# Dummy products ahead of the first projection, and the order of the last FFN products, in a fused two-block kernel

**Profile.** One profiled execution on the slowest core, in us unless ns is written; L12 is line 12 of the kernel. 1 busy time (PEld: TensorE's weight loads), 2 busy tenths in 40 slices (PEclk: granted clock), 3 DMA queues, 4 the chain that ended last, 5 costly groups with the idle time before them and its releaser, 6 DMA issues.

```text
span 955.5 us, 13593 instructions
## 1 busy us (share of the span) xinstructions
PE 927.5 (97%) x5393; PEld 711.2 (74%) x5393; DVE 601.5 (63%) x853; ACT 426.0 (45%) x629; POOL 86.5 (9%) x76
## 2 busy tenths in 40 slices
PE   7999999999999999999999999999999999999995
PEld 7998788888999999998899977678786343444332
DVE  4668778788767777766889946555756233423334
ACT  5545863674554434435734446674335121212112
POOL 6001000000000000000000045453100000000000
PEclk8999999999999999999999999999999999999999
DMA  9845788745677778756586772315796999999993
GB/s 332 283 147 178 262 310 297 270 136 194 203 254 274 263 269 293 264 205 209 186 315 206 262 264 90 126 50 206 269 380 252 391 420 420 419 420 420 420 418 128
DMA packets 80181, 255.73 MB, mean 268 GB/s; under 512 B 4587, under 2 KB 8402, under 8 KB 66674
## 3 DMA queue, kind: packets, MB, share of 16 engines
q1 hardware_dynamic: 77792, 249.72, 70.4%
q0 software_dynamic: 1760, 4.82, 1.7%
q10 hardware_dynamic: 562, 0.27, 0.1%
HBM read 253.75 MB, written 1.05 MB: 267 GB/s over the span
## 4 chain that ended last, share of the span: by engine, by line
PE 72%; DVE 12%; DMA 9%; ACT 4%; issue 2%; POOL 1%; SPq 0%; DVEq 0%; ACTq 0%
PE gemm_ps L1303 10%; PE gemm_ps L837 6%; PE gemm_ps L841 6%; PE gemm_ps L843 6%; PE gemm_ps L842 6%; PE gemm_ps L839 6%; PE gemm_ps L838 6%; PE gemm_ps L1349 5%; DVE w_lo L493 4%; DMA arena<-in_w_exp_up_dram 3%; DMA ring<-in_w_in_dram 2%; PE mix_ps L837 2%; PE mix_ps L838 2%; PE mix_ps L839 2%; PE mix_ps L1123 2%
## 5 line engine op out<-in xcount | busy, mean ns | idle before, releaser
L487 ACT ACTIVATE w_hi<-ring 128x1024 fp32r<-128x1024 f32 (+2 forms) x222 | 226.2, 1035 | 227.9 <-PE gemm_ps L843 80.0
L493 DVE TENSOR_TENSOR w_lo<-ring,w_hi 128x1024 fp32r<-128x1024 f32 (+2 forms) x202 | 235.9, 1190 | 99.2 <-ACT w_hi L487 98.1
L841 PE MATMUL gemm_ps<-acts,w_hi 128*128 128x256 f32 x640 | 183.4, 287 | 4.7 <-DVE acts L2043 2.9
L843 PE MATMUL gemm_ps<-acts,w_lo 128*128 128x256 f32 x640 | 182.3, 285 | 0.0
L842 PE MATMUL gemm_ps<-acts,w_hi 128*128 128x256 f32 x640 | 182.3, 285 | 0.0
L837 PE MATMUL gemm_ps<-w_hi,acts 128*128 128x512 f32 (+2 forms) x448 | 174.3, 389 | 3.9 <-DVE w_lo L493 2.9
L839 PE MATMUL gemm_ps<-w_hi,acts 128*128 128x512 f32 (+2 forms) x448 | 169.7, 379 | 0.0
L838 PE MATMUL gemm_ps<-w_lo,acts 128*128 128x512 f32 (+2 forms) x448 | 169.3, 378 | 0.0
L841 PEld LDWEIGHTS gemm_ps<-acts,w_hi 128*128 128x128 f32 x640 | 124.1, 194 | 6.0 <-DVE acts L2043 3.2
L842 PEld LDWEIGHTS gemm_ps<-acts,w_hi 128*128 128x128 f32 x640 | 124.1, 194 | 0.3
L843 PEld LDWEIGHTS gemm_ps<-acts,w_lo 128*128 128x128 f32 x640 | 124.0, 194 | 0.0
(11 more groups left out here) (384 smaller groups left out, 1289.6 us busy)
## 6 DMA issues: line engine op xcount, KB each, us to landing
ring<-in_w_in_dram SPq DMA_DIRECT2D x56, 1024.0 KB, 6.0
ring<-in_w_mod_dram SPq DMA_DIRECT2D x32, 1024.0 KB, 5.3
late_ring<-in_w_exp_down_dram SPq DMA_DIRECT2D x22, 1024.0 KB, 18.2
ring<-in_w_ffn_in_dram SPq DMA_DIRECT2D x20, 1024.0 KB, 7.2
late_ring<-in_w_exp_up_dram SPq DMA_DIRECT2D x18, 1024.0 KB, 12.4
late_ring<-in_w_exp_gate_dram SPq DMA_DIRECT2D x16, 1024.0 KB, 15.0
ring<-in_w_ffn_out_dram SPq DMA_DIRECT2D x11, 1024.0 KB, 5.9
ring<-in_w_exp_gate_dram SPq DMA_DIRECT2D x10, 1024.0 KB, 15.7
```

The source lines that it names most:

```text
L487: nc.scalar.activation(part(w_hi, u), raw_unit(u), ACT.Copy).then_inc(hi_made, 1)
L493: eng.tensor_tensor(part(w_lo, u), raw_unit(u), part(w_hi, u), ALU.subtract).then_inc(lo_made[unit["maker"]], 1)
L841: mm(dst, wh, xh, start=a_, stop=False, skip_group_check=True)
L843: last = mm(dst, wl, xh, start=False, stop=b_, skip_group_check=True)
```

**Starting point.**

| | us |
|---|---|
| median of 3 runs | 959.05 (958.66 to 960.36) |
| span of the profiled execution | 955.5 |
| TensorE busy | 927.5 (97%) |
| TensorE weight loads (beside products) | 711.2 (74%) |
| VectorE busy | 601.5 (63%) |
| ScalarE busy | 426.0 (45%) |
| GpSimd busy | 86.5 (9%) |
| DMA | 255.73 MB, mean 268 GB/s |

**Computes.**

```python
xn = rms_norm(x, norm_mix_g)
proj = xn @ w_in                       # first product of the kernel
h = x + mixer(proj, ...) @ w_out
t = rms_norm(h, norm_ffn_g)
g, u = split(t @ w_ffn_in)             # gate and up, 2816 columns each
x2 = h + (silu(g) * u) @ w_ffn_out     # down
h_c = modulate(rms_norm(ctx, norm1_g), csh1, csc1)
k_c, v_c = h_c @ w_k, h_c @ w_v        # context's keys and values
h_l = modulate(rms_norm(x2, norm1_g), sh1, sc1)
q, k, v, f, ga, gf = h_l @ w_in_2      # then attention, Fourier branch, experts
```

**Patch.** Five more dummy products (two passes each, as before) stand on TensorE behind the turning of the first rows. ScalarE and VectorE make the first two of the eight column tiles of the normalised rows ahead of the first weight unit instead of behind it. Context's columns, made ahead of the FFN, are kept in float32 (`TF_C`) through the FFN, and split again from there for the values; the second turning, its scaling and its bank steps go, and the SiLU buffer moves to make room. The last group's up product, and its weight chunk, move ahead of the fifth group's down product; in VectorE's program the low halves of that down product's first two units now follow the last `hidden`, and in ScalarE's the split of context's columns precedes the rest of that down product's high halves.

```diff
--- before
+++ after
@@ -105,6 +105,7 @@
 PARTNER = [(lane + 16) % 32 for lane in range(32)]
 FIRST_TABLES = TABLE_AT["ones"][0]
 FIRST_CLOCK = 8
+LATER_CLOCK = 5
 
 
 ROWS = {}
...
@@ -164,11 +165,13 @@
 
     out.append(ffn("ffn_g", 0))
     for i in range(FFN_GROUPS):
-        out.append(ffn("ffn_u", i))
-        out += next_mods(i < FFN_MODS[0])
-        if i + 1 < FFN_GROUPS:
+        if i < FFN_GROUPS - 1:
+            out.append(ffn("ffn_u", i))
+            out += next_mods(i < FFN_MODS[0])
             out.append(ffn("ffn_g", i + 1))
-        out += next_mods(i < FFN_MODS[1])
+            out += next_mods(i < FFN_MODS[1])
+        if i == FFN_GROUPS - 2:
+            out.append(ffn("ffn_u", i + 1))
         out.append(ffn("ffn_o", i))
         out += next_mods(i < FFN_MODS[2])
     out += [("vc", cols(w_in2, V_OFF + COL * i)) for i in range(2)]
...
@@ -340,8 +343,8 @@
         JUNK = at(14872, D)
         TMP = at(14872, TT, COL)
         TF = at(0, KT, SEQ)
-        SILU = at(9472, 2, 4, SEQ)
-        TF_C, TF_C2 = at(8200, KT, SEQ), at(16384, KT, SEQ)
+        SILU = at(16384, 2, 4, SEQ)
+        TF_C = at(8200, KT, SEQ)
 
         def sg(c, t):
             return at(c * 1024 + t * COL if c < 6 else (17944, 16408)[c - 6] + t * COL, COL)
...
@@ -495,7 +498,7 @@
 
         step = {}
         n_steps = 0
-        for name, n in (("in", 6), ("gate", 8), ("branch", 8), ("kc0", 1), ("out1", 2), ("kc1", 1), ("ffn", 12), ("ctx2", 2), ("vc", 2), ("q", 2), ("f", 1), ("k", 2), ("v", 2), ("g2", 4),
+        for name, n in (("in", 6), ("gate", 8), ("branch", 8), ("kc0", 1), ("out1", 2), ("kc1", 1), ("ffn", 12), ("vc", 2), ("q", 2), ("f", 1), ("k", 2), ("v", 2), ("g2", 4),
                         ("y", 4), ("out2", 2), ("mod_g2", 2)):
             step[name] = n_steps
             n_steps += n
...
@@ -879,11 +880,16 @@
             pe.wait_ge(sem("exponent_and_pad"), 2)
             for n in range(FIRST_CLOCK):
                 mm(bank(step["in"], 0)[:, 0:SEQ], XC[:, 0, 0:P], XC[:, 0, 0:SEQ], start=True, stop=True)
+            def keep_first_clock(n):
+                for i in range(n):
+                    mm(bank(step["in"], 0)[:, 0:SEQ], XC[:, 0, 0:P], XC[:, 0, 0:SEQ], start=True, stop=True)
+
             pe.wait_ge(sem("vec_rows"), 16 * (len(ACT_ROWS) + 1))
             x1_turn(0)
             pe.wait_ge(sem("pool_rows"), 16 * len(POOL_ROWS))
             nc.tensor.transpose(FEATS_TURNED, VROWS[0:N_ROWS, :], ident[0:N_ROWS, 0:N_ROWS]).then_inc(sem("consts_turned"), 1)
             x1_turn(1)
+            keep_first_clock(LATER_CLOCK)
 
             i = index["in"][0]
             for c in range(2):
...
@@ -1055,21 +1061,20 @@
                 return lambda t: tokens(None, t, src=hidden_at(r)[:, e % 2])
 
 
-            up(index["ffn_g"][0], gate_step(0), 1)
-            for c in range(FFN_GROUPS):
-                up(index["ffn_u"][c], up_step(c), 1)
-                if c + 1 < FFN_GROUPS:
-                    up(index["ffn_g"][c + 1], gate_step(c + 1), 1)
-                else:
-                    for half in range(2):
-                        p = step["ctx2"] + half
-                        pair_free_wait(pe, p)
-                        pe.nop().then_inc(made[p % 2], 2)
-                        turn("ctx2", CTX, range(2 * half, 2 * half + 2))
+            def ffn_down(c):
                 pe.wait_ge(sem("ffn_hidden"), c + 1)
                 outs = [(PM[:, 2 * t + half, :], "rows", down(0, c)(t), slice(half * COL, (half + 1) * COL), True,
                          (sem("ffn_made"), t * half)) for t in range(TT) for half in range(2)]
                 product(index["ffn_o"][c], outs, first=(c == 0), final=(c == FFN_GROUPS - 1))
+
+            up(index["ffn_g"][0], gate_step(0), 1)
+            for c in range(FFN_GROUPS - 1):
+                up(index["ffn_u"][c], up_step(c), 1)
+                up(index["ffn_g"][c + 1], gate_step(c + 1), 1)
+                if c == FFN_GROUPS - 2:
+                    up(index["ffn_u"][c + 1], up_step(c + 1), 1)
+                ffn_down(c)
+            ffn_down(FFN_GROUPS - 1)
             cols_ready("ctx2")
             for c in range(2):
                 pair_free_wait(pe, step["vc"] + c)
...
@@ -1535,8 +1540,6 @@
                         kw["bias"] = shift(k)
                         fn = ACT.Identity
                     link(A(full[:, k, :], src, fn, **kw))
-                if name == "ctx2":
-                    act.nop().then_inc(freed[(step["ctx2"] + 1) % 2], 2)
                 if r is None:
                     act.nop().then_inc(cols_act, 1)
                 else:
...
@@ -1565,9 +1568,10 @@
                 A(JUNK, x[:, t, :], ACT.Square, accum_out=ss[:, j:j + 1]).then_inc(squares, 1)
                 act.wait_ge(squares, j + 1)
             act.dma_start(WS, a["w_spatial"][0].rearrange("g t s -> t g s")).then_inc(sem("last_rows_in"), 16)
-            hi_up_to(0)
             act.wait_ge(sem("consts_read"), 1)
             for k in range(KT):
+                if k == 2:
+                    hi_up_to(0)
                 if k % 2 == 0:
                     act.wait_ge(turned, k // 2 + 1)
                 A(place[:, 0, 0, k, :], turned_to("x1", k), ACT.Copy, scale=feat("norm_mix_g", k)).then_inc(cols_act, 1)
...
@@ -1704,9 +1708,11 @@
                     A(SILU[:, c % 2, 2 * b:2 * b + 2, :], bank(p, b), ACT.Silu).then_inc(sem("silu_done"), 1)
                     act.wait_ge(sem("silu_done"), 2 * c + b + 1)
                     act.nop().then_inc(freed[p % 2], 1 if c < FFN_GROUPS - 1 else 2)
+            hi_for("ffn_u", 5)
+            act.wait_ge(sem("ffn_hidden"), FFN_GROUPS)
+            A(place[:, 1, 0, 4:KT, :], TF_C[:, 4:KT, :], ACT.Copy).then_inc(cols_act, 1)
             hi_for("ffn_o", 4)
             hi_up_to(units_of[index["vc"][0]][1])
-            cols("ctx2", 1, TF_C2, scale=lambda k: modT[:, 1, k, 1:2], shift=lambda k: modT[:, 0, k, 1:2])
             hi_up_to(units_of[index["vc"][1]][0])
 
             act.wait_ge(sem("lam_sums"), 2)
...
@@ -1986,8 +1992,6 @@
                     else:
                         ins = V_.tensor_scalar(full[:, k, :], src, scale(k), shift(k), ALU.mult, ALU.add)
                 link(ins)
-                if name == "ctx2":
-                    V_.nop().then_inc(freed[step["ctx2"] % 2], 2)
                 link(V_.tensor_copy(place[:, r, 0, 0:4, :], full[:, 0:4, :]))
                 V_.tensor_tensor(place[:, r, 1, 0:4, :], full[:, 0:4, :], place[:, r, 0, 0:4, :], ALU.subtract).then_inc(cols_dve, 1)
 
...
@@ -2036,9 +2040,10 @@
                 V_.tensor_scalar(XN[:, t, :], x[:, t, :], r, None, ALU.mult).then_inc(rows_ready, 1)
             dve.wait_ge(sem("consts_turned"), 1)
             V_.tensor_copy(feat_cols[:, :], FEATS_TURNED).then_inc(sem("consts_read"), 1)
-            lo_up_to(0)
             dve.wait_ge(sem("consts_read"), 1)
             for k in range(KT):
+                if k == 2:
+                    lo_up_to(0)
                 dve.wait_ge(cols_act, k - k % 2 + 2)
                 ins = V_.scalar_tensor_tensor(place[:, 0, 1, k, :], turned_to("x1", k), feat("norm_mix_g", k), place[:, 0, 0, k, :],
                                               ALU.mult, ALU.subtract)
...
@@ -2260,8 +2265,6 @@
             add_out1(1)
             norm_rows("x2", x, XN, True)
             lo_to("kc", 1, 3)
-            dve.wait_ge(rows_ready, TT * (TURN["x2"] + 1))
-            V_.nop().then_inc(rows_ready, TT)
             cols("x2", 1, TF, scale=lambda k: feat("norm_ffn_g", k))
             def hidden(p, buf, dst, tiles, done):
 
...
@@ -2278,15 +2281,13 @@
                     for j in range(2):
                         link(V_.tensor_tensor(lamv[:, 2 * j, :], lamv[:, 2 * j, :], lamv[:, 2 * j + 1, :], ALU.mult))
                         V_.tensor_reduce(ds[:, j:j + 1], lamv[:, 2 * j, :], AX.X, ALU.add).then_inc(sem("lam_sums"), 1)
-                if c >= 1:
+                if 1 <= c < FFN_GROUPS - 1:
                     lo_to("ffn_o", c - 1, -1)
                     mod_dots(c - 1 < FFN_MODS[2])
                 lo_to("ffn_u", c, -1)
                 mod_dots(c < FFN_MODS[0])
                 if c < FFN_GROUPS - 1:
                     lo_for("ffn_u", c)
-                else:
-                    lo_to("ffn_o", c, -1)
                 dve.wait_ge(sem("silu_done"), 2 * c + (2 if c < FFN_GROUPS - 1 else 1))
                 if c >= 2:
                     dve.wait_ge(sem("ffn_made"), c - 1)
...
@@ -2295,10 +2296,12 @@
                 if c < FFN_MODS[1]:
                     lo_to("ffn_g", c + 1, -1)
                     mod_dots(1)
-            lo_to("vc", 0, 0)
-            first_cols("ctx2", 1, TF_C2, scale=lambda k: modT[:, 1, k, 1:2], shift=lambda k: modT[:, 0, k, 1:2])
-            lo_to("vc", 0, 1)
-            rest_cols("ctx2", 1, TF_C2)
+            lo_to("ffn_o", 4, 1)
+            link(V_.tensor_copy(place[:, 1, 0, 0:4, :], TF_C[:, 0:4, :]))
```

(10 more changed lines are left out.)

**After the run.** Slower: a run takes 0.59% more time than it did.

The change made the kernel slower: 964.26 us in the median of 5 runs (963.23 to 966.79) against 958.86 beside it, a ratio of 1.0059 (1.0041 to 1.0077), so 5.4 us. Measured again later it was 1.0034 (1.0016 to 1.0053), 3.3 us; the two intervals overlap, and both lie above 1. The profiled execution took 966.79 us, the slowest of the first five, and its span is 965.0 us against 955.5 before, so its lag of 9.5 us is larger than the loss to be explained.

The account below looks back on a forecast made before the run. The prediction took TensorE to bound the kernel nearly everywhere. It summed 959.05 us, 0 for the start and plus 1.1 for the FFN to 960.2 us, with a range of 957.4 to 963.4.

Parts of the forecast that it names:

- the second turning: FFN: turning context again took 2.20 us of TensorE, the sixth down product began 2.22 us behind; both go.
- The stall: FFN, fifth down's first low half behind last hidden: TensorE stands 3.3 us where it lost 2.2, plus 1.1 us.
- the halved clock: Behind the FFN stall, if the clock halves as long as at the start: about 2.7 us more, 962.9 us.
- The start: 13 to 19 us: held clock gives back some 2.7 us, but the weight piece's landing doesn't move: counted 0.

Follow-up runs that it names:

- the FFN's part of the change alone: The whole change without the five dummy products and the early column tiles, against the kernel before: 962.72 us, ratio 1.0037.
- the start's part alone: The kernel before with only the five dummy products and the two early column tiles added: 958.38 us, ratio 0.9987.

**Why the prediction was wrong.**

It forecast a loss of 1.1 us, at 960.2 us, and kept a range up to 963.4. The direction was right and the size was not: the first measurement was 964.26 us, beyond the range, and the second a ratio of 1.0034, a loss of 3.3 us.

**The main cause** is one place in VectorE's order. The change moves the last up product ahead of the fifth down, but leaves that down's first low halves behind the last hidden, which must wait for that same up product. TensorE therefore stands 3.29 us, and its clock halves around the end of the stall. With these two low halves made ahead of the last hidden and nothing else moved, the wait is gone, TensorE gains 2.3 us over the FFN's last products where it had lost 2.8 to 3.9, and the kernel took 958.95 us, no longer slower (ratio 0.9995, 0.9976 to 1.0013).

**The stall was foreseen, with its size.** It was worked out as 3.3 us from VectorE's rows, less 2.2 for the second turning that goes: 1.1 us. With dummy products in the stall, so that the clock stayed up, TensorE lost 1.19 us there. That step held.

**The step that failed is the halved clock, priced but left out of the sum.** The prediction named a halved clock behind this stall as another case, 2.7 us more and 962.9 us in all, and put nothing for it into its sum. In all three traces with the stall the clock fell: it cost 1.6 us where it fell 0.7 to 0.8 us behind the restart (two traces), and 2.7 us where it fell inside the stall. The kernel before had shown it. There an idle stretch of 2.9 us ahead of the first products (the last number of this line of TensorE's timeline) was followed by 6 us at a granted clock of 0.51:

```profile
12.96 0.58 PE L841 MATMUL gemm_ps<-acts,w_hi 128*128 128x256 f32 x1 [2.93 <-DVE acts L2043]
```

A stall of 3.3 us is longer than that one, so the halved clock belonged in the sum: 1.2 for the late half and 1.6 to 2.7 for the clock make 2.8 to 3.9 us, and the FFN's part of the change alone measured 3.5 us (2.0 to 5.0). That row's price was on the high side: in two more traces with the same start, behind idle stretches of 2.6 and 3.0 us, the clock from 13 to 19 us was 0.72. And with 2.7 us in it the sum would have been 962.9, still 1.4 short of the first measurement; that rest is open, as said below.

The Trainium skill, in "TensorE: Matmul & The Clock Gate", section "What's actually happening", says that the gate's watch is "free-running" and isn't reset by the kernel's start. The traces agree: the same stall, at the same place in the program, brought a halved clock from 0.8 us behind its end in one execution and from 1.0 us ahead of its end in another.

**The start was counted as nothing, and that held, but not quite for the reason given.** The reason was that a weight piece of the second chunk lands no earlier, so that a TensorE that comes earlier only waits longer for it. The dummy products kept the clock up from 13 to 19 us (51 products instead of 28), and none of it reached the end. The piece's landing did move, between 28.2 and 30.3 us in the five traces with them, 28.4 and 29.3 in two without, 29.95 before; and TensorE's place at 60 us was never further ahead than the landing. What was not counted: TensorE, now 2.7 to 3.1 us ahead at 30 us (1.1 to 1.4 in the two traces without the dummy products), waits longer for that piece, and in three of five traces its clock falls in these waits or behind them. In two of them that cost 1.4 and 1.5 us; in the third it was back up when the last unit came. With the start's part alone the kernel took 958.38 us, no change that can be told (0.9987, 0.9969 to 1.0006).

**The last part of the FFN without the second turning is a gain of 2.3 us** where nothing stalls, close to the 2.2 counted for the turning, and the change gave it away. With the low halves made first and the start's part left out, the kernel took 956.86 us, a ratio of 0.9982 (0.9967 to 0.9997).

**What stays open.** 2.8 to 3.9 us in the FFN and 0 to 1.5 at the start explain 3.3 us, and 5.4 only at the edge. Whether the first measurement's further microsecond or two come with the change isn't settled. Its profiled execution lost 2.5 us more in the routing stretch, at 715 to 735 us, where TensorE's clock halves in the kernel before too (for 3.4 us). In five traces what is lost there goes with the place where the clock falls. In three it fell ahead of the product that needs a result of VectorE and was low for 6.8 us, and 1.0 to 1.1 us were lost; one of them is the whole change again, another the start's part alone. In the two others, the first of the change and that of the FFN's part alone, TensorE waited 2.0 us for that result and the clock was low for 6.8 us behind the wait: 2.5 and 2.6 us. Whether the change moves the fall isn't shown.

**What to carry to other kernels.**

When a product is moved ahead on one engine, look at the other engines' queues for the operands of what now follows it: a half that could have been made in 3.7 us of idle time stood behind work that waits for the moved product. Price a stall of TensorE with the clock behind it: where the trace before shows an idle stretch of like length followed by a halved clock, that cost goes into the sum, and here it (1.6 to 2.7 us) was larger than the stall's own net cost (1.2). Time won ahead of a weight piece's landing was not won here, and where the clock fell in the longer wait 1.4 to 1.5 us were lost by it.

**What was not expected of the hardware.**

The clock need not fall within the stall that brings it down: after 3.29 us idle, three products ran at the full rate before it fell at 438.9. And two shorter waits can do the same: with 1.27 us and 2.13 us idle and products between them the clock fell, and 1.5 us were lost, where the single wait of 1.24 us before had left it at 1.00. They need not: in two other executions waits of 0.93 and 2.14 us, and of 0.27 and 2.13, left it at 1.00, while 0.18 and 2.13 brought it down.
